# The last three blocks' tokens by transposes of fetched rows instead of one-hot products

**Profiler page.** One profiled execution on the slowest core, in us unless ns is written; L12 is line 12 of the kernel. 1 busy time (PEld: TensorE's weight loads), 2 busy tenths in 40 slices (PEclk: granted clock), 3 DMA queues, 4 the chain that ended last, 5 costly groups with the idle time before them and its releaser, 6 DMA issues.

```text
span 1071.7 us, 21582 instructions
## 1 busy us (share of the span) xinstructions
PE 1048.7 (98%) x7982; PEld 951.8 (89%) x7982; DVE 789.1 (74%) x1317; ACT 691.5 (65%) x1247; POOL 75.5 (7%) x113
## 2 busy tenths in 40 slices
PE   8999999999999999999999999999999999999997
PEld 8999788999999899988899999998989988888886
DVE  6856667877777796567687777777787769568995
ACT  7675666655555777568565555567975558457884
POOL 1002500000000000242030000000000000100000
PEclk9999999999999999999999999999999999999999
DMA  7643114656665455511456656564543326968992
GB/s 270 193 150 116 43 63 167 194 189 183 182 191 188 124 181 158 164 35 61 138 170 201 190 176 185 187 180 133 160 141 114 104 104 212 389 228 331 374 359 82
DMA packets 51689, 187.82 MB, mean 175 GB/s; under 512 B 6176, under 2 KB 6336, under 8 KB 51360
## 3 DMA queue, kind: packets, MB, share of 16 engines
q1 hardware_dynamic: 49104, 178.95, 51.0%
q0 software_dynamic: 2512, 7.88, 2.1%
HBM read 184.71 MB, written 3.67 MB: 176 GB/s over the span
## 4 chain that ended last, share of the span: by engine, by line
PE 83%; ACT 7%; DVE 6%; DMA 2%; issue 2%; POOLq 0%; POOL 0%; SPq 0%; DVEq 0%; ACTq 0%
PE bank L1850 23%; PE bank L1851 22%; PE bank L1852 22%; PE bank L1951 4%; DMA ring<-wtiles 1%; PE bank L1935 1%; ACT w L2334 1%; DVE x L2700 1%; DVE act L2683 1%; PE bank L2144 1%; DVE w L2659 1%; PE bank L2015 1%; DVE sq L2691 1%; PE bank L758 1%; PE bank L954 1%
## 5 line engine op out<-in xcount | busy, mean ns | idle before, releaser
L2659 DVE TENSOR_TENSOR w<-ring,w 128x1024 fp32r<-128x1024 f32 x240 | 293.0, 1224 | 98.1 <-ACT w L2334 97.5
L1850 PE MATMUL bank<-act,w 128*128 128x256 f32 x1136 | 324.3, 286 | 2.8 <-DVE w L2659 2.5
L1851 PE MATMUL bank<-act,w 128*128 128x256 f32 x1136 | 321.4, 283 | 0.0
L1852 PE MATMUL bank<-act,w 128*128 128x256 f32 x1136 | 321.3, 283 | 0.0
L2334 ACT ACTIVATE w<-ring 128x1024 fp32r<-128x1024 f32 x240 | 252.8, 1055 | 69.7 <-PE bank L1852 47.8
L1850 PEld LDWEIGHTS bank<-act,w 128*128 128x128 f32 x1136 | 217.6, 192 | 7.6 <-issue 3.6
L1851 PEld LDWEIGHTS bank<-act,w 128*128 128x128 f32 x1136 | 217.7, 192 | 1.7
L1852 PEld LDWEIGHTS bank<-act,w 128*128 128x128 f32 x1136 | 217.7, 192 | 0.0
L2969 DVE SCALAR_TENSOR_TENSOR region<-bank,pf,region 128x255 f32<-128x255 f32 (+1 forms) x176 | 84.8, 482 | 33.9 <-ACT region L2616 23.7
L1850 PE MATMUL bank<-w,hid 128*128 128x512 f32 x206 | 80.8, 392 | 0.0
L2616 ACT ACTIVATE region<-bank,pf 128x256 f32<-128x256 f32 x88 | 49.5, 562 | 48.3 <-PE bank L1852 40.5
(11 more groups left out here) (482 smaller groups left out, 1964.5 us busy)
## 6 DMA issues: line engine op xcount, KB each, us to landing
ring<-wtiles SPq DMA_DIRECT2D x240, 512.0 KB, 3.6
ring<-etiles SPq DMA_DIRECT2D x33, 512.0 KB, 5.1
act_raw<-etiles SPq DMA_DIRECT2D x33, 512.0 KB, 5.4
sq<-etiles SPq DMA_DIRECT2D x22, 512.0 KB, 5.3
cst<-etiles SPq DMA_DIRECT2D x8, 512.0 KB, 5.5
region<-packp POOLq DMA_DIRECT2D x4, 512.0 KB, 4.4
cst<-consts SPq DMA_DIRECT2D x1, 1176.5 KB, 10.8
x<-xt SPq DMA_DIRECT2D x2, 512.0 KB, 5.4
```

Source lines behind the costliest of these rows:

```text
L1850: t.matmul(out_, still[:, 0], moving[:, 0], start=first, stop=False)
L1851: t.matmul(out_, still[:, 0], moving[:, 1], start=False, stop=False)
L1852: return t.matmul(out_, still[:, 1], moving[:, 0], start=False, stop=last)
L2659: v.tensor_tensor(w_lo[:, s, :], ring[:, s, :], w_hi[:, s, :].bitcast(F32), ALU.subtract).then_inc(lo_ready, 1)
```

**Old kernel.**

| | before |
|---|---|
| median of 3 runs | 1074.46 us (1073.7 to 1075.69) |
| profiled execution, its time / its span | 1073.52 us / 1071.7 us |
| granted TensorE clock, mean | 0.997 of full |
| TensorE busy | 1048.7 us (98%) |
| VectorE busy | 789.1 us (74%) |
| ScalarE busy | 691.5 us (65%) |
| GpSimd busy | 75.5 us (7%) |
| chain that ended last | PE 83%, ACT 7%, DVE 6%, DMA 2% |

**Task.**

```python
x = x + mix @ w_out[l]
x = x + hier_moe(rms_norm(x, ffn_norm_g[l]), ...)

def hier_moe(h, wg, bg, we, be, w_gate, w_up, w_down):
    t = h.reshape(-1, D)                     # 256 x 1024
    glog = (t @ wg + bg).astype(f32)
    g_onehot = jax.nn.one_hot(jnp.argmax(glog, axis=-1), N_GROUPS, dtype=f32)
    ...
    gates = (g_onehot[:, :, None] * w_local[:, None, :]).reshape(T, N_EXPERTS) * p_group
    for e in range(N_EXPERTS):               # 16
        hid = jax.nn.silu(t @ w_gate[e]) * (t @ w_up[e])      # 256 wide
        y = y + gates[:, e:e + 1] * (hid @ w_down[e])
```

**Patch.** The one-hot products of the last three blocks are gone. In their place the turns of experts 1 to 9 also transpose 128 x 128 squares of `x_placed`: a turn takes two squares with each gated block it turns, into the half of the same bank that the gated block leaves free (two blocks a turn in experts 1 to 3, one in experts 4 to 9, 24 squares in all). ScalarE scales and copies both squares ahead of the gated block, VectorE takes their low parts behind that of the gated block. The first such turn waits until the fetched rows are in; the first up products of a group wait for its block's squares. Two waits for the second gather, of the first down products and of the tile loads 15 to 19, are now for the first gather alone.

```diff
+PLACED_AT = {1: ((2, 0), (2, 1)), 2: ((2, 2), (2, 3)), 3: ((3, 0), (3, 1)), 4: ((3, 2),), 5: ((3, 3),),
+             6: ((4, 0),), 7: ((4, 1),), 8: ((4, 2),), 9: ((4, 3),)}
+PLACED_ORDER = [at for i in sorted(PLACED_AT) for at in PLACED_AT[i]]
+def placed_count(b, pair):
+    return 8 + 2 * PLACED_ORDER.index((b, pair))
...
             def expert_up(i):
                 p, e = STEPS[i]
+                if e == 0 and p:
+                    pe.wait_ge(*ga_lo(placed_count(p + 1, KD // 2 - 1) + 2))
...
                 if i == 0:
-                    pe.wait_ge(*ga_lo(2 * KD))
+                    pe.wait_ge(*ga_lo(KD))
...
                         mm = transpose(bank[2 + n if p == 0 else 1][:, jj * P:(jj + 1) * P],
                                        hidv[:, hidden_place(i, n), jj * P:(jj + 1) * P])
+                    if i in PLACED_AT:
+                        to, pair = PLACED_AT[i][n]
+                        if PLACED_ORDER.index((to, pair)) == 0:
+                            pe.wait_ge(*rows_in(16 * BLOCKS))
+                        for jj in range(2):
+                            k = 2 * pair + jj
+                            mm = transpose(bank[2 + n if p == 0 else 1][:, S + jj * P:S + (jj + 1) * P],
+                                           x_placed[to][:, k * P:(k + 1) * P])
                     mm.then_inc(ht_done.sem, 1)
...
                     expert_up(i)
-                if i == 0:
-                    pe.wait_ge(*pm_ready(2))
-                    for k in range(KD):
-                        pe.wait_ge(*ga_lo(KD + k - 3 if k >= 4 else KD))
-                        gather(bank[4 + k % 4][:, 0:PLACES - S], k, S, PLACES)
...
                     act.wait_ge(*ht_done(hidden_count(i - 1) + n + 1))
-                    a.activation(hid_hi[:, hidden_place(i, n), :], bank[2 + n if p == 0 else 1][:, 0:S],
-                                 ACT.Copy).then_inc(ex_hi.sem, 1)
+                    here = bank[2 + n if p == 0 else 1]
+                    if i in PLACED_AT:
+                        to, pair = PLACED_AT[i][n]
+                        for jj in range(2):
+                            k = 2 * pair + jj
+                            a.activation(act_g[:, 0, k, to * P:(to + 1) * P], here[:, S + jj * P:S + (jj + 1) * P], ACT.Copy,
+                                         scale=pb_("ffn", k)).then_inc(ga_hi.sem, 1)
+                    a.activation(hid_hi[:, hidden_place(i, n), :], here[:, 0:S], ACT.Copy).then_inc(ex_hi.sem, 1)
...
                     silu(0)
-                    for k in range(KD):
-                        gathered_hi(act_g[:, 0, k, S:PLACES], bank[4 + k % 4][:, 0:PLACES - S], KD + k)
...
+                    if i in PLACED_AT:
+                        to, pair = PLACED_AT[i][n]
+                        for jj in range(2):
+                            k, places = 2 * pair + jj, slice(to * P, (to + 1) * P)
+                            dve.wait_ge(*ga_hi(placed_count(to, pair) + jj + 1))
+                            v.scalar_tensor_tensor(act_g[:, 1, k, places], here[:, S + jj * P:S + (jj + 1) * P], pb_("ffn", k),
+                                                   act_g[:, 0, k, places].bitcast(F32), ALU.mult, ALU.subtract).then_inc(ga_lo.sem, 1)
...
                     hidden(0)
-                    for k in range(KD):
-                        gathered_lo(act_g[:, 1, k, S:PLACES], bank[4 + k % 4][:, 0:PLACES - S], act_g[:, 0, k, S:PLACES], KD + k)
...
                 if RAWS + FEW_RAWS <= n < 2 * RAWS:
-                    sp.wait_ge(*ga_done(2 * KD))
+                    sp.wait_ge(*ga_done(KD))
```

More of the change, by code:

```diff
@@ L1729, in hidden_lo @@
                     dve.wait_ge(*ex_hi(hidden_count(i - 1) + n + 1))
-                    v.tensor_tensor(hid_lo[:, at_, :], bank[2 + n if p == 0 else 1][:, 0:S], hid_hi[:, at_, :].bitcast(F32),
+                    here = bank[2 + n if p == 0 else 1]
+                    v.tensor_tensor(hid_lo[:, at_, :], here[:, 0:S], hid_hi[:, at_, :].bitcast(F32),
                                     ALU.subtract).then_inc(ex_lo.sem, 1)
+                    if i in PLACED_AT:
[5 more added lines that the diff above has]
+                                                   act_g[:, 0, k, places].bitcast(F32), ALU.mult, ALU.subtract).then_inc(ga_lo.sem, 1)
             def rows_of_places():
```

**Predicted.** TensorE was taken to set the time: 4.15 us back from the removed gather, less 2.64 for transposes and 0.4 for a VectorE wait, gave 1.1 us less, 1073.3 us, range 1071.9 to 1074.9.

**After the run.** The edit hardly moved the run time (+0.3%).

With the change the kernel took 1077.51 us (median of 20 runs, 1075.48 to 1081.44), beside 1074.28 us for the kernel before (20 runs): a ratio of 1.003, 95% interval 1.0023 to 1.0037. It became 3.2 us slower, where 1.1 us less was forecast; the time is above the range of 1071.9 to 1074.9.

What follows compares the result with a forecast made beforehand.

Steps and rivals of the forecast that it cites:

- are asked for earlier too, and should be in before the second turn: Fetched rows, at the second expert's turn: requested earlier, expected in before that turn; no wait counted and no duration given.
- don't feed a wait: Transfers of tiles that start earlier: claimed to feed no wait, so nothing was added to the sum.
- The gain at the removed gather: TensorE, second gather removed: 5.55 us of products go, but a covered wait appears, so about 4.15 us come back.
- near 902.8: First expert's turn: after the gating product ends at 902.53 and two last transposes, TensorE goes on here instead of at 906.95.
- The transposes' price: TensorE, spread over nine experts: 24 added transposes at 0.11 us each cost 2.64 us.
- VectorE's backlog: Fifth expert's added pair ahead of four result sums pushes the gating product some 0.8 us; TensorE waits 0.3 to 0.6 us, once.
- strongest way to the other side: Added pairs fill VectorE in each one-block expert; several turns wait, over 2 us in all: 1075.3 us.

**Why the prediction was wrong.**

**The main cause is the wait for the fetched rows.** The prediction said that they "are asked for earlier too, and should be in before the second turn", the turn of the second expert, which is the first to transpose squares of them. They were asked for 4.7 us earlier (the last fetch at 911.2 instead of 915.9 us), but landed 13.0 us after that, and TensorE stood still for 2.63 us until 924.28. With the later tile loads held back until the rows were in, the same fetch landed in 7.2 us, that wait was gone, and the kernel took 1074.36 us, a ratio to the kernel before of 1.0008 (0.9999 to 1.0017) in place of 1.003 (1.0023 to 1.0037). What made the fetch slow is thereby shown: tile loads that keep the 16 DMA engines full. The rival, that the fetch is slow by its own descriptors, falls, at least for 5.8 of the 13.0 us. So a second sentence of the prediction fails with the first: the transfers of tiles that start earlier "don't feed a wait". They fed this one, through the fetch beside them.

The trace of the kernel before held the answer: the last fetch was issued at 915.9 us and landed 12.5 us later, at 928.4, while the second turn started at 923.25. The change brought that turn forward by 2.65 us and the landing by 4.8 us, both counted from the first expert's last six-column products, which leaves some 3 us of the 5. No duration for the fetch stood in the sum at all. It was taken for short because nothing had waited for it, and nothing had because the rows weren't used before 969.80.

The Trainium skill, DMA: Bandwidth & Descriptors, section on queues, rings and completion order, says that each DMA engine takes turns between the queues that have work for it. The traces agree in kind: beside a full queue of loads the fetch went on, but took 13.0 us against 7.2.

**The gain at the removed gather was over-sized: 4.15 us forecast, 2.65 us in the trace.** The prediction took off the 5.55 us of one-hot products less the wait that they had covered, the one for the first expert's gating product. That wait was there: TensorE stood still for 1.25 us. What failed is the step that it goes on "near 902.8" from there at the old pace. Up to the pause it had run twenty products of only six columns and a few wide ones; behind the pause the granted clock was at 0.50 for some 3 us, which is 1.2 GHz, so four transposes and six products took about twice their time. With six products that leave no result put into the pause, and the loads held, the clock stayed at 1.00 in the trace, and the stretch from the first expert's last six-column products to the second turn took 20.58 us, 3.90 less than before, close to the 4.15 forecast. Over whole executions the mean granted clock was 0.9963 in 42 with the pause and 0.9977 in 18 in which such products fill it. In the medians this term is not told from noise: a ratio of 1.0000 (0.9991 to 1.0009) with the six products, 1.0008 (0.9999 to 1.0017) without.

**The transposes' price was right.** 24 at 0.11 us gave 2.64 us in the forecast; put into the kernel before by themselves, they lengthened its trace by 2.66 us and its time to 1.0029 (1.0017 to 1.0041) of it.

**VectorE's backlog was the right mechanism in the right place, mis-sized.** The prediction had the fifth expert's added pair of low parts push the gating product behind the first group's result sums, so that TensorE waits 0.3 to 0.6 us, once, ahead of the sixth expert's turn. The wait was 0.90 us and cost about 1.05 us: with the loads held, taking the fifth expert's pair away from in front of the result sums shortened the trace behind the second turn from 147.23 to 146.19 us. The pair's two low parts took 0.60 us. But VectorE also reached them late, as ScalarE now evicts the squares ahead of the gated block (0.36 us in the chain before it): the sum had the first in it, not the second. That this second part makes the difference is read from the chain; no run took it away alone. The prediction's strongest way to the other side had several turns wait for this backlog, for 1075.3 us; only one turn waited for it, and the time of 1077.51 us lies beyond even that, by another mechanism.

The sum as the traces have it, with the 2.65 us that the removed gather gave: -2.65 + 2.66 (transposes) + 1.05 (VectorE) + 2.85 (rows) = 3.9 us more, as the two traces differ (3.93), beside 3.2 us in the medians. Against the forecast of 1.1 us less that is 5.0 us: 2.85 of the rows, 1.5 of the gather and 0.65 of VectorE. Without the wait for the rows, about 1 us more would be left, and the change would still not have been faster than before.

**What to carry to other kernels.**

When a change gives a transfer a new and earlier reader, look up when that transfer landed in the old trace, even if nobody waited for it: a landing without a waiter is in no list of waits, and it can take 13 us while bulk loads are under way. The transfer can then be helped by holding back loads that have slack, which here took the wait away for one added wait on the queue of loads. Work that is taken off the bounding engine gives back only what lies beyond the next wait that it covered; price that wait at both clock levels.

**What the runs showed of the hardware that was not expected.**

The clock fell to its lower level around a pause of TensorE of only 1.1 to 1.3 us, behind products of six columns, in three traces of four with that pause (stretches of 5 us at 0.75, 0.66 and 0.52). In two of them it fell during the pause. In the third it had fallen at about 900.2 us, some 0.6 us ahead of the pause, while TensorE was still busy. In the fourth, with the squares one expert later, a pause of 1.29 us left it at 1.00 (that execution's mean clock was 0.999, those of the kernel's five others 0.994 to 0.998). The four traces without the pause stayed at 1.00 there. The longer standstill of 2.63 us, behind wide products, left the clock at 1.00 as well. So the length of a pause alone doesn't decide it here, and whether the narrow products ahead of it do isn't shown. The Trainium skill, TensorE: Matmul & The Clock Gate, Part 1, says of the slow start that it varies from run to run of the same kernel. Whether a fall in the middle of a kernel varies like that no run here shows, as there is one trace of each kernel.

The row fetch comes in five indirect transfers. The last of them took 12.1 to 13.0 us from issue to landing in the five traces in which the later tile loads ran beside it, and 7.2, 8.2 and 9.0 us in the three with these loads held.
